# Two chained transformer blocks on Trainium2: the modulation sums of two layers moved to other stages, and the second block's first projection in three passes

**Profile.** One profiled execution on the slowest core, in us unless ns is written; L12 is line 12 of the kernel. 1 busy time (PEld: TensorE's weight loads), 2 busy tenths in 40 slices (PEclk: granted clock), 3 DMA queues, 4 the chain that ended last, 5 costly groups with the idle time before them and its releaser, 6 DMA issues. The chain is left out here.

```text
span 4628.4 us, 66658 instructions
## 1 busy us (share of the span) xinstructions
PE 4169.2 (90%) x25838; PEld 3307.0 (71%) x25838; DVE 2389.7 (52%) x4600; ACT 1558.6 (34%) x2088; POOL 1450.3 (31%) x601
## 2 busy tenths in 40 slices
PE   5999987869999999999999959799969987997988
PEld 3777765748888888788888824388857865775866
DVE  5777666858886888333333365456543213433211
ACT  2545542223334444322222210144324412433421
POOL 2333322324443333344444400011114432322432
PEclk9999998989999999999999979799989999998999
DMA  3222227823334555555555426200013321212321
GB/s 149 100 103 96 101 87 258 289 78 130 127 128 159 181 181 181 175 188 186 191 189 188 153 70 193 84 3 3 3 37 97 98 105 46 69 50 66 98 99 56
DMA packets 272559, 555.17 MB, mean 120 GB/s; under 512 B 16712, under 2 KB 150472, under 8 KB 267376
## 3 DMA queue, kind: packets, MB, share of 16 engines
q1 hardware_dynamic: 272368, 552.55, 35.2%
HBM read 472.71 MB, written 79.77 MB: 119 GB/s over the span
## 5 line engine op out<-in xcount | busy, mean ns | idle before, releaser
L1680 POOL TENSOR_TENSOR peer_wl<-peer_wf,peer_wh 128x1024 fp32r<-128x1024 f32 x272 | 706.4, 2597 | 993.1 <-ACT peer_wh L1693 993.1
L1767 PE MATMUL peer_y<-peer_xh,peer_wh 128*128 128x512 f32 x1152 | 455.8, 396 | 30.7 <-DVE peer_xl L1839 30.7
L1693 ACT ACTIVATE peer_wh<-peer_wf 128x1024 fp32r<-128x1024 f32 x272 | 286.4, 1053 | 548.1 <-PE peer_y L1769 518.4
L1769 PE MATMUL peer_y<-peer_xh,peer_wl 128*128 128x512 f32 x1152 | 449.5, 390 | 0.0
L1768 PE MATMUL peer_y<-peer_xl,peer_wh 128*128 128x512 f32 x1152 | 449.4, 390 | 0.0
L1798 PE MATMUL peer_y<-peer_twh,peer_wh 128*128 128x512 f32 x1024 | 405.9, 396 | 11.0 <-DVE peer_twl L1907 11.0
L1799 PE MATMUL peer_y<-peer_twl,peer_wh 128*128 128x512 f32 x1024 | 405.6, 396 | 0.0
L1800 PE MATMUL peer_y<-peer_twh,peer_wl 128*128 128x512 f32 x1024 | 405.6, 396 | 0.0
L659 POOL TENSOR_TENSOR br_wl<-br_wf,br_wh 128x1024 fp32r<-128x1024 f32 x80 | 196.5, 2456 | 395.7 <-ACT br_wh L863 395.7
L1907 DVE TENSOR_TENSOR peer_twl<-peer_gout,peer_twh 128x512 fp32r<-128x512 f32 x128 | 90.7, 709 | 443.7 <-ACT peer_twh L1754 443.7
L1964 POOL TENSOR_TENSOR up_wl<-up_wf,up_wh 128x1024 fp32r<-128x1024 f32 x88 | 211.2, 2400 | 342.8 <-ACT up_wh L1993 342.8
(11 more groups left out here) (516 smaller groups left out, 8961.3 us busy)
## 6 DMA issues: line engine op xcount, KB each, us to landing
peer_wf<-in_u SPq DMA_DIRECT2D x128, 512.0 KB, 3.2
peer_wf<-in_v SPq DMA_DIRECT2D x128, 512.0 KB, 3.3
up_wf<-in_w_gu SPq DMA_DIRECT2D x88, 512.0 KB, 3.5
br_wf<-in_w_in SPq DMA_DIRECT2D x80, 512.0 KB, 3.2
mix_aw<-in_w_ada SPq DMA_DIRECT2D x40, 1024.0 KB, 7.5
acts<-peer_aout SPq DMA_DIRECT2D x128, 256.0 KB, 2.0
gates<-peer_gout SPq DMA_DIRECT2D x16, 2048.0 KB, 7.3
peer_gout<-gates SPq DMA_DIRECT2D x32, 1024.0 KB, 7.7
```

Source lines behind the costliest of these rows:

```text
L1680: nc.gpsimd.tensor_tensor(wl[:, t % SLOTS], wf[:, t % 2], wh[:, t % SLOTS], ALU.subtract).then_inc(w_low, 1)
L1693: nc.scalar.activation(wh[:, t % SLOTS], wf[:, t % 2], ACT.Copy).then_inc(w_high, 1)
L1767: nc.tensor.matmul(out, wh[:, slot, k], xh[:, k], start=(k == 0), stop=False)
L1769: last = nc.tensor.matmul(out, wl[:, slot, k], xh[:, k], start=False, stop=(k == KT - 1))
```

**Starting point.**

- median of 3 runs: 4625.04 us
- the profiled execution: 4630.16 us
- its span, first to last instruction: 4628.4 us
- TensorE busy: 4169.2 us, 90% of the span
- VectorE busy: 2389.7 us, 52%
- ScalarE busy: 1558.6 us, 34%
- GpSimd busy: 1450.3 us, 31%
- HBM: 472.71 MB read, 79.77 MB written
- granted TensorE clock, mean: 0.950 of full

**Task.**

```python
mod = jax.nn.silu(c) @ w_ada[l] + b_ada[l]                  # 1024 x 6144 weights for each layer
h = x * (1.0 + scale1) + shift1
x = layer_norm(ALPHA * x + gate1 * mixed, ln1_g[l], ln1_b[l])
# second block, first layer
xs = x[None] + xx[None] * mix[:, None, None, :]             # six mixes of x with its shifted copy
for i, n in enumerate(RW_SEGS):                             # 1024, 64, 1024, 1024, 64, 160
    outs.append(xs[i] @ w_in[:, off:off + n])
```

**Patch.**

- `mix_phase` keeps layer one's 16 halves only (`MIX_ADA`), over tiles 1 to 20; `finish` has no second part.
- Layer two's sums go to the value stage of `peer_phase`: 24 pieces of 128 x 4 x 512, each a 1 MB load from SyncE's queue into a half of `C.H` at every fourth tile from 5; 96 steps of VectorE, one behind each value tile from 8 to 103; 48 column matmuls after the first eviction, and the bias at the end, before the norm.
- Layer three's sums go to the first `up` stage: 24 pieces loaded from ScalarE's queue, spread over half rounds 2 to 19 behind the high part of the hidden tile; steps on VectorE behind the low part; columns on TensorE three half rounds later; the bias at the end. Both `up` stages are written out instead of looped.
- `rwkv_project_phase` uses three passes for its 24 tiles, with a ring of 12 source tiles, GpSimd subtractions and four banks. The four narrow products, still plain fp32, come first, and their mixes are kept in `rkv`.

Cut to its core, indentation reduced; of the last function only added lines stand here:

```diff
+def ada_piece(io, layer, n):
+    c, h = divmod(n, 2)
+    return io["w_ada"][12 * layer + c][:, 4 * h:4 * h + 4]
+def ada_step(nc, acc, out, w, csil, k):
+    if k == 0:
+        return nc.vector.tensor_scalar(acc, w, csil[:, 0:1], None, ALU.mult)
+    return nc.vector.scalar_tensor_tensor(out=out if k == KT - 1 else acc, in0=w, scalar=csil[:, k:k + 1], in1=acc,
+                                          op0=ALU.mult, op1=ALU.add)
+def add_bias(nc, C, link, layer, sums):
+    at = 48 * layer
+    link(nc.vector.tensor_tensor(C.mod[:, at:at + 48], sums, C.v("b_ada", at, 48), ALU.add))
+    for part_n in (1, 4):
+        col = at + 8 * part_n
+        link(nc.vector.tensor_scalar(C.mod[:, col:col + 8], C.mod[:, col:col + 8], 1.0, None, ALU.add))
...
-MIX_ADA = 40
+MIX_ADA = 16
...
-LAST_ADA = 28
-OF_LAYER0 = 16
+LAST_ADA = 20
...
-    csil = C.csil[:, 0:8] if h < OF_LAYER0 else C.csil[:, 8:16]
-    ada_half_sums(nc, link, asum[:, h % 2], part[:, h % 2], aw[:, h % RING], csil, weighted)
-def finish(layer):
-    dve.wait_ge(summed, MIX_ADA if layer else OF_LAYER0)
-    at, end = (48, 96) if layer else (16, 48)
-    link(nc.vector.tensor_tensor(C.mod[:, at:end], mods[:, layer, 0:end - at], C.v("b_ada", at, end - at),
-                                 ALU.add))
-    for part_n in (1, 4):
-        col = 48 * layer + 8 * part_n
-        if layer or part_n == 4:
-            link(nc.vector.tensor_scalar(C.mod[:, col:col + 8], C.mod[:, col:col + 8], 1.0, None, ALU.add))
+    ada_half_sums(nc, link, asum[:, h % 2], part[:, h % 2], aw[:, h % RING], C.csil[:, 0:8], weighted)
+def finish():
+    dve.wait_ge(summed, MIX_ADA)
+    link(nc.vector.tensor_tensor(C.mod[:, 16:48], mods[:], C.v("b_ada", 16, 32), ALU.add))
+    link(nc.vector.tensor_scalar(C.mod[:, 32:40], C.mod[:, 32:40], 1.0, None, ALU.add))
...
-        finish(0)
+        finish()
     for h in halves_of(t):
         sums(h)
     if t >= 1 and t != T - KT:
         take(t - 1)
-finish(1)
...
+def step_at(e):
+    n = e - 8
+    return n if 0 <= n < 12 * KT else None
 acc = banks[:, 0:2]
...
+if e % 4 == 1 and (e - 5) // 4 in range(PIECES):
+    n = (e - 5) // 4
+    if n >= 2:
+        sp.wait_ge(stepped, 4 * (n - 1))
+    sp.dma_start(C.H[:, 4 * (n % 2):4 * (n % 2) + 4], ada_piece(io, 1, n)
+                 ).then_inc(piece_loaded[n % 2], 16)
...
+pe.wait_ge(stepped, 12 * KT)
+pe.wait_ge(x_done, 1)
+for c in range(12):
+    for n in range(4):
+        last = nc.tensor.matmul(banks[:, 0, 4 * c + n:4 * c + n + 1], part_of(c)[:, n * P:(n + 1) * P],
+                                C.ones[:, 0:1], start=True, stop=True)
+last.then_inc(columns_s, 1)
...
+if step_at(e) is not None:
+    c, k = divmod(step_at(e), KT)
+    n = 2 * c + k // 4
+    if k % 4 == 0:
+        dve.wait_ge(piece_loaded[n % 2], 16 * (n // 2 + 1))
+    if k:
+        dve.wait_ge(stepped, KT * c + k)
+    ada_step(nc, part_of(c), part_of(c), C.H[:, 4 * (n % 2) + k % 4], C.csil[:, 8:16], k
+             ).then_inc(stepped, 1)
...
+    dve.sem_inc(x_done, 1)
     nc.vector.scalar_tensor_tensor(out=C.X[:, k], in0=C.X[:, k], scalar=ALPHA, in1=wts[:, r],
                                    op0=ALU.mult, op1=ALU.add)
+dve.wait_ge(columns_s, 1)
+add_bias(nc, C, link, 1, banks[:, 0, 0:48])
...
+def pieces(at):
+    n = PIECES * (at - 2) // 18
+    end = PIECES * (at - 1) // 18
+    return range(n, end) if layer == 0 and 2 <= at < 20 else range(0)
 with ph.block() as block:
...
+def columns(c):
+    pe.wait_ge(stepped, KT * (c + 1))
+    for n in range(4):
+        last = nc.tensor.matmul(mods[:, 4 * c + n:4 * c + n + 1], part[:, c % 4, n * P:(n + 1) * P],
+                                C.ones[:, 0:1], start=True, stop=True)
+    last.then_inc(columns_s, 1)
+for i in range(ROUNDS):
     for b in range(BANKS):
         s = b % SLOTS
+        if b % 2 == 0:
+            for n in pieces(2 * i + b // 2 - 3):
+                if n % 2:
+                    columns(n // 2)
...
+def load_piece(n):
+    if n >= 2:
+        act.wait_ge(stepped, 4 * (n - 1))
+    act.dma_start(C.H[:, 4 * (n % 2):4 * (n % 2) + 4], ada_piece(io, 2, n)
+                  ).then_inc(piece_loaded[n % 2], 16)
+def next_pieces(at):
+    if layer == 0 and at == 1:
+        act.wait_ge(x_low, KT)
+        load_piece(0)
+        load_piece(1)
+    for n in pieces(at):
+        if n + 2 < PIECES:
+            load_piece(n + 2)
...
+    next_pieces(2 * i - 1)
     if more:
         w_highs(i + 1, 0)
     silu(i, 1)
     if more:
         w_highs(i + 1, 1)
     hid_highs(i, 1)
+    next_pieces(2 * i)
 for b in range(SLOTS):
...
+def steps(n):
+    c, h = divmod(n, 2)
+    dve.wait_ge(piece_loaded[h], 16 * (c + 1))
+    if h == 0 and c >= 4:
+        dve.wait_ge(columns_s, c - 3)
+    for k in range(4 * h, 4 * h + 4):
+        if k:
+            dve.wait_ge(stepped, KT * c + k)
+        ada_step(nc, asum[:, c % 2], part[:, c % 4], C.H[:, k], C.csil[:, 8:16], k
+                 ).then_inc(stepped, 1)
+for i in range(ROUNDS):
...
+        for m in pieces(2 * i + n):
+            steps(m)
+if layer == 0:
+    dve.wait_ge(columns_s, 12)
+    add_bias(nc, C, link, 2, mods[:])
...
+TILES, SLOTS, BANKS, STAGE, RING = 24, 2, 4, 4, 12
+DECAY_MIX, A_MIX, G_MIX = 1, 4, 5
+BIG_MIXES = (0, 2, 3)
...
+small = (rkv[:, 0:8], rkv[:, 8:16], rkv[:, 0:8])
+        sp.dma_start(wf[:, 0], w_tile(io["w_rw"], 0)).then_inc(loaded[0], 16)
+        sp.dma_start(wf[:, 1], w_tile(io["w_rw"], 1)).then_inc(loaded[1], 16)
+        for t in range(SLOTS, TILES):
+            sp.wait_ge(w_low, t - SLOTS + 1)
+            sp.dma_start(wf[:, t % SLOTS], w_tile(io["w_rw"], t)).then_inc(loaded[t % SLOTS], 16)
+    @block.gpsimd
+    def _(pool):
+        for t in range(TILES):
+            pool.wait_ge(w_high, t + 1)
+            nc.gpsimd.tensor_tensor(wt[:, t % SLOTS], wf[:, t % SLOTS], wh[:, t % SLOTS], ALU.subtract
+                                    ).then_inc(w_low, 1)
+        def mix(dst, which, k):
+            return nc.vector.scalar_tensor_tensor(out=dst, in0=diff[:, k], scalar=C.v("mix", 8 * which + k),
+                                                  in1=C.H[:, k], op0=ALU.mult, op1=ALU.add)
+        def low(j):
+            dve.wait_ge(x_high, j + 1)
+            nc.vector.tensor_tensor(xl[:, j % RING], stage[:, j % STAGE], xh[:, j % RING], ALU.subtract
+                                    ).then_inc(x_low, 1)
+            nc.vector.tensor_scalar(diff[:, k, 0:1], C.H[:, k, 0:1], -1.0, None, ALU.mult).then_inc(diff_s, 1)
+            dve.wait_ge(diff_s, k + 1)
+            mix(small[0][:, k], DECAY_MIX, k).then_inc(small_mixed, 1)
+        for k in range(KT):
+            mix(small[1][:, k], A_MIX, k).then_inc(small_mixed, 1)
+        dve.wait_ge(small_done, 1)
+        for k in range(KT):
+            mix(small[2][:, k], G_MIX, k).then_inc(small_mixed, 1)
+        for j in range(len(BIG_MIXES) * KT):
+            n, k = divmod(j, KT)
+            mix(stage[:, j % STAGE], BIG_MIXES[n], k).then_inc(mixed, 1)
+            if j:
+                low(j - 1)
+        low(len(BIG_MIXES) * KT - 1)
+        at = 0
+        for n, width in enumerate((64, 64, P)):
+            for k in range(KT):
+                pe.wait_ge(small_mixed, KT * n + k + 1)
+                last = nc.tensor.matmul(sacc[0:width, n], ws[:, k, at:at + width], small[n][:, k],
+                                        start=(k == 0), stop=(k == KT - 1))
+            last.then_inc(small_done, 1)
+            at += width
+        product(nc, sacc[0:32, 3], ws[:, :, 256:288], small[2], KT).then_inc(small_done, 1)
+        for t in range(TILES):
+            n, slot = t // KT, t % SLOTS
+            pe.wait_ge(w_low, t + 1)
+            if t >= BANKS:
+                pe.wait_ge(kept, t - BANKS + 1)
+            out = acc[:, t % BANKS]
+            for k in range(KT):
+                j = KT * n + k
+                if t % KT == 0:
+                    pe.wait_ge(x_low, j + 1)
+                nc.tensor.matmul(out, wh[:, slot, k], xh[:, j % RING], start=(k == 0), stop=False)
+                nc.tensor.matmul(out, wh[:, slot, k], xl[:, j % RING], start=False, stop=False)
+                last = nc.tensor.matmul(out, wt[:, slot, k], xh[:, j % RING], start=False, stop=(k == KT - 1))
+                if t % KT == KT - 1 and k < KT - 1:
+                    last.then_inc(freed, 1)
+            last.then_inc(projected, 1)
+        def w_highs(t):
+            if t >= TILES:
+                return
+            act.wait_ge(loaded[t % SLOTS], 16 * (t // SLOTS + 1))
+            if t >= SLOTS:
+                act.wait_ge(projected, t - SLOTS + 1)
+            nc.scalar.activation(wh[:, t % SLOTS], wf[:, t % SLOTS], ACT.Copy).then_inc(w_high, 1)
+        def high(j):
+            act.wait_ge(mixed, j + 1)
+            if j >= RING:
+                n, k = divmod(j - RING, KT)
+                act.wait_ge(freed, (KT - 1) * n + k + 1) if k < KT - 1 else act.wait_ge(projected, KT * (n + 1))
```

(25 more changed lines are left out.)

123 lines of the change are left out of this document (29 added, 94 removed).

**Forecast.** TensorE, 90% busy, was taken as the bound, so time moves only where it waits or does avoidable work. Terms -66, 0, +7, +9, -70 sum to -120: 4630.2 becomes 4510, or 4505 for a median, range 4478 to 4545.

**Outcome.** New time over old: 0.9753, so faster.

| | before | after |
|---|---|---|
| median of the runs | 4626.46 us (4 runs, 4618.53 to 4629.71) | 4510.58 us (4 runs, 4509.06 to 4513.29) |
| span of the profiled execution | 4628.4 us | 4508.1 us |
| TensorE busy | 4169.2 us, 90% | 4116.5 us, 91% |
| VectorE busy | 2389.7 us, 52% | 2515.6 us, 56% |
| granted TensorE clock, mean | 0.950 | 0.958 |

The ratio of the two kernels is 0.9753, with a 95% interval from 0.9736 to 0.977. The change makes the kernel 2.5% faster. VectorE does more work than before: most of its sums moved out of stages in which somebody waited for them, and the operations that GpSimd holds up became longer (the value stage's weights operation went from a mean of 1.12 us to 2.35).

A forecast was written before the change was run, and what follows sets the result against it.

The forecast's parts named there:

- Mix, -66: First block's mixer stage: 40 halves cut to 16 saves 66 us, bounds -80 and -35.
- Rival A: Mix keeps its two-tile loop, bound by landing latency, not bytes: gain 39 instead of 66, 4532 us; chance 0.12.
- Value stage, 0: Value stage: 96 steps and 24 pieces hide under TensorE's 5.60 us tiles, cost 0, bounds 0 and +67.
- steps of 0.75 and a few of 2.8: Sign in the value stage: tiles stay at 5.60 us, with VectorE steps of 0.75 us and a few of 2.8.
- Rival C: Value stage: GpSimd holds both step and weights operation in one tile, 6.3 us for 5.60, +67, 4572; chance 0.04.
- Rival D: Value stage: pieces collide with value weights in SP's queue, deciding from 5.0 us a piece; +172, 4677; chance 0.03.
- End of the value stage, +7: Value stage's end: 48 column matmuls after the first eviction add 7 us, bounds +3 and +11.
- 40 of 96 records at 0.11 and 56 at 0.20 to 0.21: Columns at the value stage's end: full clock for 40 records, then about half clock, 16 us in all.
- the norm starts cold as before: Norm behind the value stage: starts with a cold clock as before the change, so no added cost.
- First up stage, +9: First up stage: twelve groups of four columns at 0.18 add 8.6, bias 0.5; bounds +9 and +52.
- Rival B: First up stage late: each of 24 load issues holds ScalarE 4.78 us, +43, 4548; chance 0.08.
- rwproj, -70: Second block's first projection: three passes, and its sums, loads and columns gone, save 70 us; bounds -60 and -77.

The follow-up runs named there:

- the part alone: Only the mix part of the change put into the kernel before, layer two's modulation left as bias alone: 4562.3 us, ratio 0.987.
- the later halves: The changed kernel with the mix stage's sixteen halves moved to tiles 7 to 22, one in each: 4502.6 us.
- the two experiments with before's mix stage: Kernel before with only the new projections, 4554.6 us; kernel before with layer three's sums removed from plain fp32 projections, 4590.6 us.
- the second: Profile of the changed kernel run again unaltered, beside three experiments: 4509.8 us, ratio 0.9748.

**Why the prediction was right.**

The forecast was 4505 within 4478 to 4545, and 4510.58 was measured; against the profiled execution's own time the sum was 4510, and that of the kernel after is 4509.8. Term by term:

1. **Mix, -66.** Measured 68.2 between the traces and 67.1 with the part alone. The tiles 3 to 8 were forecast at 48 us and took 45.8, the rest at 133 and took 132.4, the start at -2 and it was -1.9. Rival A (the two-tile loop stays) is refuted by those tiles. What the sum left in place by design, odd waits of VectorE's halves, is 11.7 us that the later halves win. Not in the sum: 5.5 us less behind the stage. That stretch scatters: the two experiments with before's mix stage took 51.7 and 48.8 there, before's own profile 53.6, and the kernels with the new mix stage 47.7 to 51.2. So it is scatter more than gain. Mix itself scatters too: with before's code it took 267.2, 264.7 and 263.1, with the changed one 196.0 to 202.1.
2. **Value stage, 0.** 719.3 us in both, and zero even with three times the steps. The order that the prediction wrote out (low split, step, GpSimd's subtraction, the weights operation held) is the order of the rows above, and VectorE is through with it 1.43 us before the next low split. Its sign of "steps of 0.75 and a few of 2.8" was half right: no step was held, and the weights operation was, at over 2.6 us in 82 of 128 tiles (11 before). Rival C falls with its mechanism and not only with its size: the earlier trace rows showed one of three operations held, as here, and it had priced two. The Trainium skill (SBUF — State Buffer, Who interferes with whom) says of a VectorE instruction and a GpSimd instruction that contend for the shared ports that their order of issue decides who blocks. The trace agrees: the weights operation behind GpSimd's start takes 2.90 us, and 0.68 where another operation meets it. The experiments add that operations queued in front of the held one do not pay. Rival D did not come. The DMA issues of the kernel after (count, KB each, median us to landing) have the value stage's pieces, from SyncE, later than the 5.0 us from which it was to decide, and yet no reader was late. The prediction gives no working for that 5.0, and it was too low a mark:

```profile
peer_gout<-acts SPq DMA_DIRECT2D x128, 256.0 KB, 5.5
...
H<-in_w_ada SPq DMA_DIRECT2D x24, 1024.0 KB, 6.9
H<-in_w_ada ACTq DMA_DIRECT2D x24, 1024.0 KB, 5.0
```
3. **End of the value stage, +7.** It cost 9.6 in the first profile and 8.0 in the second. The step that was mis-sized is "40 of 96 records at 0.11 and 56 at 0.20 to 0.21": the price of a record at either level was right, but the lower level came after 1.9 us of columns and not after 4.4 as in the earlier trace rows. There they came behind other products without a stop; here TensorE had stood for about 1 us (2592.6 to 2593.7) first. Whether that is the reason was not tested. Behind it "the norm starts cold as before" left out up to 3 us: the two norms took 62.0 to 62.4 us in eight of the nine profiles that have the columns at the stage's end or in the norm, and 59.2 in the ninth; 59.2, 59.2, 60.1 and 60.1 in four of the five without, and 63.1 in the fifth. Two profiles thus break the rule, and in the kernel with the columns in the norm 1.6 of the 3 us were lost ahead of them (8.74 for 7.13), so what part of the 3 us the columns cost, if any, stays open.
4. **First up stage, +9.** Measured 10.6, all of it columns. The term that was mis-sized is the price of a column: 0.18, from the one tile boundary in the earlier trace rows, where 10.6 over the 44 columns between full products are 0.24. The last four and the bias, put at 0.5, cost nothing that shows. Steps, pieces and issues cost nothing, as forecast (242.7 us with them and no columns). Rival B fell at its price: 23 of the 24 issues on ScalarE took 0.33 to 0.45 us and one 1.38, forecast 0.5, not 4.78.
5. **rwproj, -70.** Measured 71.7 between traces and 72.0 alone. The first tile began 37.7 us after the stage's start, forecast 38.1; the 24 tiles took 130.9 (130.5 to the last one's last start and its 0.4), forecast 132.3, with nothing lost at the two changes of mix.

The terms measured are -68.2, 0, +9.6, +10.6 and -71.7, together -119.7, for the forecast's -120; the spans differ by 120.3. The four small errors (mix and rwproj 4 too careful, the two places of columns 4 too cheap) cancelled. So did what no term spoke of: 5.5 us less behind mix and 2.5 less at the end, 3.1 more in the norms and 4.1 more in the later mixer stage. That the total fits to a microsecond is luck; that each term was within 3 us is not.

**What to carry to other kernels.**

Work moved off an engine that is waited for is free only as far as somebody else's pace covers it, and the cover is read per tile: VectorE could take 5.3 us of a 5.6 us tile here, the most that was tried. The part that cannot be hidden is what lands on the engine that sets the pace, here 48 one-column products, so place those where that engine idles (a norm's scaling) and not at a stage's end. Spread side work over the tiles in which its engine has room, not evenly from the first ones on: one half a tile from tile 7 on was worth 11.7 us of the stage.

**What the runs showed of the hardware.**

- A matmul with one moving column in fp32 costs 0.12 us a record between full products (10.6 us for 88, granted clock 0.99) and 0.17 to 0.20 when nothing else runs (15.97 us for 96 at a clock of 0.66, 18.82 at 0.55). TensorE counts as busy for 18.82 of 18.90 us there, and yet its clock is mostly at 1.2 GHz, the lower of its two levels.
- An operation with a single SBUF tensor is held as well: in the kernel with doubled steps, the first step of a chunk reads one piece and a column of scalars, takes 0.48 us in the one copy and 2.68 in the one that meets GpSimd's subtraction, each of ten times.

```profile
2102.05 0.48 DVE L284 TENSOR_SCALAR peer_scratch<-H,csil 128x512 f32<-128x512 f32 x1
2102.45 2.68 DVE L284 TENSOR_SCALAR peer_parts<-H,csil 128x512 f32<-128x512 f32 x1
```

- Stages with the same code differ by several microseconds between profiles (the second block's second mixer stage 287.6 to 293.9, from the last down matmul to the end 29.8 to 33.4). A difference of 4 us in one stage of two single profiles is no finding in this kernel.
